# Attention filler pieces placed by running cost, and the first turn evicted by VectorE

## The edit

The function that spread pieces over the slots is removed. It gave every piece at least one slot of its own and the spare slots to the dearest pieces, wherever there were no more pieces than slots. Now every unit goes into the slot that the running sum of the units' costs points to. In attentions with two turns, the first turn's eviction is done by VectorE (behind the row maxima and slot 0) in place of ScalarE (where it stood ahead of the Exp); on TensorE slot 0 comes ahead of the first turn, slot 1 ahead of the product with V, and the second turn goes behind slot 2. With one turn the order within an iteration stays.

```diff
     def units_at(self, i, slot):
         g, q = self.items[i]
         if g == 3:
             return g, []
-        return g + 1, self.slots(g + 1).get(3 * q + slot, [])
-
-    def slots(self, g):
-        slots, pieces = 3 * (self.nq - 1), [self.units(self, g, p) for p in range(self.count(self, g))]
-        out = {}
-        if len(pieces) > slots:
-            total, done = sum(n * c for n, c in pieces), 0
-            for p, (n, c) in enumerate(pieces):
-                for u in range(n):
-                    out.setdefault(done * slots // total, []).append((p, u, n))
-                    done += c
-            return out
-        cells = [1] * len(pieces)
-        while sum(cells) < slots:
-            free = [p for p, (n, c) in enumerate(pieces) if cells[p] < n]
-            if not free:
-                break
-            cells[max(free, key=lambda p: pieces[p][0] * pieces[p][1] / cells[p])] += 1
-        at = 0
-        for p, (n, c) in enumerate(pieces):
-            for x in range(cells[p]):
-                out[at * slots // sum(cells)] = [(p, u, n) for u in part(n, x, cells[p])]
-                at += 1
-        return out
+        units = [(p, u, n, c) for p in range(self.count(self, g + 1)) for n, c in [self.units(self, g + 1, p)] for u in range(n)]
+        total, slots, done, out = sum(x[3] for x in units), 3 * (self.nq - 1), 0, []
+        for p, u, n, c in units:
+            if done * slots // total == 3 * q + slot:
+                out.append((p, u, n))
+            done += c
+        return g + 1, out
...
     for i in range(n + 2):            # attention_pe
         if i < n:
             scores_pe(k, A, i)
+            slot_pe(k, A, i, 0)
         if 1 <= i <= n and A.turns == 2:
             turn_pe(k, A, i - 1, 0)
-        if i < n:
-            slot_pe(k, A, i, 0)
+            if i < n:
+                slot_pe(k, A, i, 1)
         if 2 <= i:
             apply_pe(k, A, i - 2)
-        if i < n:
+        if 1 <= i <= n and A.turns == 1:
+            if i < n:
+                slot_pe(k, A, i, 1)
+            turn_pe(k, A, i - 1, 0)
+        if i == 0:
             slot_pe(k, A, i, 1)
-        if 1 <= i <= n:
-            turn_pe(k, A, i - 1, A.turns - 1)
         if i < n:
             slot_pe(k, A, i, 2)
+        if 1 <= i <= n and A.turns == 2:
+            turn_pe(k, A, i - 1, 1)
...
-def turned_act(k, A, i, j):
+def turned_dve(k, A, i):
+    v, tag, nt = k.dve, A.tag, A.width(i) // 128
+    v.wait_ge("mm", (tag, "turn", i, 0))
+    v.e.tensor_copy(A.turned(i, 0)[:, 0:nt, :], k.W[3][:, 0:nt * 128].rearrange("p (t k) -> p t k", t=nt)).then_inc(
+        *v.inc("turned_dve", (tag, i, 0)))
+
+
+def turned_act(k, A, i):
     a, tag, nt = k.act, A.tag, A.width(i) // 128
-    a.wait_ge("mm", (tag, "turn", i, j))
+    a.wait_ge("mm", (tag, "turn", i, A.turns - 1))
...
     for i in range(n + 2):            # attention_act
-        if 1 <= i <= n and A.turns == 2:
-            turned_act(k, A, i - 1, 0)
         if i < n:
             weigh_act(k, A, i)
             slot_act(k, A, i, 0)
+            if A.turns == 2:
+                slot_act(k, A, i, 1)
         if 2 <= i:
             attended_act(k, A, i - 2)
-        if i < n:
+        if i < n and A.turns == 1:
             slot_act(k, A, i, 1)
-        if 1 <= i <= n:
-            turned_act(k, A, i - 1, A.turns - 1)
+        if 1 <= i <= n and A.turns == 1:
+            turned_act(k, A, i - 1)
         if i < n:
             slot_act(k, A, i, 2)
+        if 1 <= i <= n and A.turns == 2:
+            turned_act(k, A, i - 1)
...
-    for i in range(n):                # attention_dve
-        weigh_dve(k, A, i)
-        slot_dve(k, A, i, 0)
-        slot_dve(k, A, i, 1)
-        normalise_dve(k, A, i)
-        slot_dve(k, A, i, 2)
+    for i in range(n + 1):
+        if i < n:
+            weigh_dve(k, A, i)
+            slot_dve(k, A, i, 0)
+        if 1 <= i and A.turns == 2:
+            turned_dve(k, A, i - 1)
+        if i < n:
+            slot_dve(k, A, i, 1)
+            normalise_dve(k, A, i)
+            slot_dve(k, A, i, 2)
```

More of the change, by code:

```diff
@@ L2887, in turn_pe @@
     if j:
-        pe.wait_ge("turned_act", (tag, i, 0))
+        pe.wait_ge("turned_dve", (tag, i, 0))
     elif i:
-        pe.wait_ge("turned_act", (tag, i - 1, A.turns - 1))
+        pe.wait_ge("turned_act", (tag, i - 1))
     for x in range(A.width(i) // 128):
@@ L2893, in turn_pe @@
     ins.then_inc(*pe.inc("mm", (tag, "turn", i, j)))
-def turned_act(k, A, i, j):
+def turned_dve(k, A, i):
[4 more added lines that the diff above has]
+def turned_act(k, A, i):
     a, tag, nt = k.act, A.tag, A.width(i) // 128
-    a.wait_ge("mm", (tag, "turn", i, j))
-    a.e.activation(A.turned(i, j)[:, 0:nt, :], k.W[3][:, 0:nt * 128].rearrange("p (t k) -> p t k", t=nt), ACT.Copy).then_inc(
-        *a.inc("turned_act", (tag, i, j)))
+    a.wait_ge("mm", (tag, "turn", i, A.turns - 1))
+    a.e.activation(A.turned(i, A.turns - 1)[:, 0:nt, :], k.W[3][:, 0:nt * 128].rearrange("p (t k) -> p t k", t=nt), ACT.Copy).then_inc(
+        *a.inc("turned_act", (tag, i)))
 def apply_pe(k, A, i):
@@ L2907, in apply_pe @@
     c0, dv = (q % 4) * 128, A.dv
-    for j in range(A.turns):
-        pe.wait_ge("turned_act", (tag, i, j))
+    if A.turns == 2:
+        pe.wait_ge("turned_dve", (tag, i, 0))
+    pe.wait_ge("turned_act", (tag, i))
     if q == 0 and g:
```

## The computation

```python
def diff_core(q, k, v, lam):                       # 4 heads, two maps each, d = 64
    s = einsum('bqhid,bkhid->bhiqk', q, k) * (DA ** -0.5)
    p = softmax(s, axis=-1)
    w = p[:, :, 0] - lam * p[:, :, 1]
    return einsum('bhqk,bkhd->bqhd', w, v)

def mla_core(qn, qr, kn, kr, v):                   # 8 heads, d = 64 + 32
    s = (einsum('bqhd,bkhd->bhqk', qn, kn) + einsum('bqhd,bkd->bhqk', qr, kr)) * MLA_SCALE
    return einsum('bhqk,bkhd->bqhd', softmax(s, axis=-1), v)

def window_gqa(...):                               # 8 query heads, 2 key heads, d = 64
    s_c, s_b = q @ context keys, where(ok, q @ keys of 3 blocks of 128, NEG_INF)
    p = softmax_with_sink(concatenate([s_c, s_b]), sink)
    return p_c @ context values + p_b @ block values

for l in range(2):
    u, uc = normed and modulated latent and context
    ya, ya_c = diff_attention(..., ctx_out)        # ctx_out = l < 1: context queries in layer 0 only
    yb, yb_c = mla(..., ctx_out)
    yw, yw_c = window_gqa(..., ctx_out)
    ...
```

## Where the time went without the edit

| | |
|---|---|
| median of 3 runs | 5474.58 us (5466.75 to 5479.94) |
| the profiled execution | 5479.94 us, span 5478.6 us, granted clock 0.951 |
| TensorE matmuls busy | 4942.2 us, 90% of the span |
| VectorE / ScalarE / GpSimd busy | 57% / 35% / 21% |
| chain that ended last | TensorE 75%, VectorE 10%, ScalarE 7% |
| scores of the latent attention (two turns) | 2696.5 to 2851.5 us and 4351.3 to 4476.6 us |
| scores of the differential attention (one turn) | 3010.6 to 3180.7 us and 4588.8 to 4724.3 us |
| scores of the windowed attention (two turns) | 3362.6 to 3445.4 us and 4860.0 to 4950.1 us |

### One profiled run, no edit

One profiled execution on the slowest core, in us unless ns is written; L12 is line 12 of the kernel. 1 busy time (PEld: TensorE's weight loads), 2 busy tenths in 40 slices (PEclk: granted clock), 3 DMA queues, 4 the chain that ended last, 5 costly groups with the idle time before them and its releaser, 6 DMA issues.

```text
span 5478.6 us, 67230 instructions
## 1 busy us (share of the span) xinstructions
PE 4942.2 (90%) x27217; PEld 4153.0 (76%) x27217; DVE 3122.6 (57%) x5388; ACT 1909.0 (35%) x2822; POOL 1176.5 (21%) x1003
## 2 busy tenths in 40 slices
PE   7998899965899999999789988979999799899999
PEld 7887777754788888888667776768888667777787
DVE  5444455579767777775444555555444544444545
ACT  3445522223733333333341423313222343333333
POOL 1111100025644545442120002200000120021000
PEclk8999999987999999999899999999999899999999
DMA  3111023412588888884103012121111101112221
GB/s 151 52 53 63 24 100 125 152 40 76 228 276 303 305 301 301 303 284 167 55 24 124 28 70 75 61 113 62 58 63 62 44 24 67 39 48 93 78 98 71
DMA packets 157444, 638.39 MB, mean 117 GB/s; under 512 B 12384, under 2 KB 62577, under 8 KB 106321
## 3 DMA queue, kind: packets, MB, share of 16 engines
q1 hardware_dynamic: 112528, 467.97, 24.1%
q0 software_dynamic: 42528, 162.98, 8.5%
q10 hardware_dynamic: 2080, 3.15, 0.2%
HBM read 597.35 MB, written 36.70 MB: 116 GB/s over the span
## 4 chain that ended last, share of the span: by engine, by line
PE 75%; DVE 10%; ACT 7%; issue 3%; DMA 3%; POOL 2%; DVEq 0%; SPq 0%; ACTq 0%; POOLq 0%
PE banks L234 63%; PE banks L2793 2%; PE banks L2892 1%; PE banks L2798 1%; DVE cols L2824 1%; ACT P L2842 1%; PE banks L2919 1%; PE banks L962 1%; DVE raw L499 1%; DVE prod L499 1%; PE banks L355 1%; PE banks L2092 1%; PE banks L308 1%; DMA X<-ctxT_in 1%; PE banks L894 1%
## 5 line engine op out<-in xcount | busy, mean ns | idle before, releaser
L234 PE MATMUL banks<-UH,spl1H 128*128 128x512 f32 (+1 forms) x1600 | 591.6, 370 | 46.6 <-issue 16.7
L196 DVE TENSOR_TENSOR spl0L<-raw,spl0H 128x2048 fp32r<-128x2048 f32 (+3 forms) x171 | 370.9, 2169 | 424.2 <-ACT spl0H L181 377.9
L234 PE MATMUL banks<-UL,spl1H 128*128 128x512 f32 (+1 forms) x1600 | 583.3, 365 | 0.0
L234 PE MATMUL banks<-UH,spl1L 128*128 128x512 f32 (+1 forms) x1600 | 582.4, 364 | 0.0
L196 DVE TENSOR_TENSOR spl1L<-raw,spl1H 128x2048 fp32r<-128x2048 f32 (+1 forms) x170 | 379.2, 2231 | 344.4 <-ACT spl1H L181 341.4
L234 PE MATMUL banks<-UH,spl0H 128*128 128x512 f32 (+2 forms) x1184 | 434.0, 367 | 41.1 <-issue 12.7
L181 ACT ACTIVATE spl1H<-raw 128x2048 fp32r<-128x2048 f32 (+1 forms) x170 | 313.5, 1844 | 440.5 <-PE banks L234 280.8
L181 ACT ACTIVATE spl0H<-raw 128x2048 fp32r<-128x2048 f32 (+3 forms) x171 | 306.2, 1790 | 422.7 <-PE banks L234 202.0
L234 PE MATMUL banks<-UL,spl0H 128*128 128x512 f32 (+2 forms) x1184 | 427.9, 361 | 0.0
L234 PE MATMUL banks<-UH,spl0L 128*128 128x512 f32 (+2 forms) x1184 | 427.2, 361 | 0.0
L234 PE MATMUL banks<-UpH,spl0H 128*128 128x384 f32 (+1 forms) x1072 | 370.7, 346 | 44.2 <-issue 23.0
(11 more groups left out here) (477 smaller groups left out, 11560.9 us busy)
## 6 DMA issues: line engine op xcount, KB each, us to landing
raw<-uT_in SPq DMA_DIRECT2D x64, 1024.0 KB
raw<-ev_in SPq DMA_DIRECT2D x64, 1024.0 KB
raw<-up_in SPq DMA_DIRECT2D x44, 1024.0 KB
raw<-ada_in SPq DMA_DIRECT2D x40, 1024.0 KB
gd<-stage SPq DMA_DIRECT2D x12, 2048.0 KB, 6.6
gt<-gd SPq DMA_DIRECT2D x32, 768.0 KB, 7.3
side<-ada_in SPq DMA_DIRECT2D x24, 1024.0 KB, 6.6
raw<-gate_in SPq DMA_DIRECT2D x24, 1024.0 KB
```

The lines of the kernel that those rows point to most:

```text
L196: v.e.tensor_tensor(s.l[:, 0:w], k.raw[j % RAW][:, 0:w], s.h[:, 0:w].bitcast(F32), ALU.subtract).then_inc(*v.inc("w_lo", j))
L234: ins = pe.e.matmul(out, x, y, start=start and i == 0 and j == 0, stop=stop and i == n - 1 and j == 2)
```

## A guess before measuring

TensorE was taken to bound the attention stages. About 25 us lost in differential stages less 15 won in two-turn stages gave 10 us slower: 5484 us, range 5461 to 5505.

## Timing with the edit

Change in run time: +0.79%.

| kernel | median | ratio to before, 95% interval |
|---|---|---|
| before | 5472.99 us (5466.75 to 5479.94) | |
| changed | 5516.11 us (5510.39 to 5517.95) | 1.0079 (1.0066 to 1.0091) |

The account below looks back on a forecast made before the run.

Parts of the forecast that it names:

- Differential stages, 22 to 28 us lost: Differential attentions: filler pieces newly sharing slots and one bank stall TensorE, 17 plus some 14 us, partly replacing present stalls.
- The second of two rotations, forecast to wait 3.5 us in five places: Differential groups where both rotations share a slot directly behind scores: five TensorE stalls of some 3.5 us, 17 us.
- only the idle time can change: TensorE in the attention stages: no matmul added or removed, so only its idle time, some 10 to 14%, can change.
- Two-turn stages, 12 to 20 us won: Stages with two turns: eviction on VectorE frees the Exp; 16 us plus neighbouring waits for norms and evictions.
- the 16 us taken for it: Windowed stages: half of TensorE's 11.4 and 20.4 us waits for the Exp, as weight loads and matmuls were counted together.
- The strongest way to the other side: Stalls let ScalarE and VectorE catch up, later waits shrink by as much; only the 15 us gain remains, 5460 us.

## Review

### Why the prediction was wrong

The forecast was 5484 us, 10 us slower, as the sum of about 25 us lost in the differential attentions and 15 won in those with two turns. Measured were 43 us slower (36 to 50 by the interval). The main cause is the new placing in the differential stages: filler pieces that follow each other closely through one bank stall TensorE, and its matmuls run slower behind the stalls. With the old placing put back there alone the kernel took 5495.93 us, 17 us over the kernel before and not 43, so that placing carries some 26 us (24.0 by the lengths of the two stages). This loss was forecast. The other 17 us were lost in the stages with two turns, where 15 were to be won.

- **Differential stages, 22 to 28 us lost: right in size, in part by luck.** They grew by 16.4 and 7.5 us, 23.9 together, and the stalls stand where they were forecast. The second of two rotations, forecast to wait 3.5 us in five places, waited 2.56 us in each of them, where it had waited 0.70 to 1.22, and the projection behind it often waited less than before. So the stalls were priced too high: TensorE's idle time grew by 14.5 us in the two stages (10.6 and 3.8), not by 22 to 28. The other 9.4 us are slower matmuls (busy 5.8 us more in layer 0, 3.7 in layer 1), and the prediction had said that only the idle time can change. The two errors cancelled. The slower matmuls belong to the placing: with the old one put back there the busy times were 152.9 and 127.4 us, as before the change (152.7 and 127.5), and not 158.5 and 131.1. TensorE's granted clock fell to 0.50 behind waits of 1.54 and 2.69 us and stayed there from 3079 to 3084 us. The Trainium skill says in "TensorE: Matmul & The Clock Gate", section "What's actually happening", that the throttled clock is the default and that activity releases it; this trace agrees, with 0.50 behind the waits and 1.00 again in the stretch from 3085 us.

- **Two-turn stages, 12 to 20 us won: this step failed.** They lost 13.2 us (windowed stages +13.4 and +0.1, latent -3.7 and +3.4). The wait for the Exp did go, as the prediction said, and it was even larger than the 16 us taken for it: that figure halved 11.4 and 20.4 us, and the 11.4 covered only part of the stage. Over the whole windowed stages the scores' matmuls alone had waited 11.8 and 9.9 us for the Exp, and 0.5 and 0.4 were left. But the step counted only the wait that was removed. VectorE's copy stands behind the masks and maxima of the next item, TensorE's second turn waits for it, and the next scores stand behind that turn: in the windowed stages the second turns waited 19.5 and 15.7 us for it. A wait was exchanged for a longer one on the same path. With the copy done twice the kernel took 46 us more in its one execution, so the copy does lie on the path. In all three pairs of kernels that differ only in which engine does this eviction, VectorE made the windowed stages longer (by 8.6 and 4.0, 8.4 and 7.4, 3.7 and 4.0 us) and the latent ones shorter (by 8.4 and 6.3, 4.8 and 4.9, 8.8 and 12.9).

- **Where the eviction did win, the new order took it back.** With the eviction alone moved, order and placing as before, the kernel took 5476.24 us, ratio 0.9998 (0.9989 to 1.0008): the latent stages won 8.4 and 6.3 us, the windowed ones lost 8.6 and 4.0. With the new order as well (old placing) it took 5484.49 us, 8.5 us over the kernel before: the latent stages, 152.5 and 128.8 us under the old order, took 158.9 and 138.1, while the windowed ones came down from 133.9 and 102.8 to 129.7 and 98.8 (the latter at a higher granted clock, 0.98 against 0.95). With the new placing the new order cost as much, 43.1 against 32.5 us. The product with V had stood between slots 0 and 1; now only the transposes do, and pieces that share one bank follow each other more closely. TensorE's waits for pieces in the latent stage of layer 1 rose from 10.6 to 17.0 us. The waits are shown; that the missing product between the slots makes them is argued from the order of the instructions, and ScalarE's order changed with TensorE's. The prediction named that change of order nowhere in its sum.

- **The remainder.** 26 us for the placing in the differential stages and 8.5 for eviction and order leave 8.6 us (7.8 by the lengths of the stages) in the two-turn stages. The prediction had no term for the new placing there, and with the placing alone these stages got no longer (6.8 us shorter together), so the loss needs the eviction or the new order beside it; the runs don't settle which. Most of it is the windowed stage of layer 0 (129.7 us with the old placing, 138.7 with the new). There VectorE once did a weight split ahead of the eviction, and the second turn waited 6.03 us; pieces waited 6.3 us for rotations. But with the eviction put ahead of slot 0 the stage took 141.3 us: the rotations and the norm were late instead. It took 137.6 us even with the eviction back on ScalarE. That this share is one of VectorE's queue as a whole is likely and not shown; which of its orders would serve this stage best was not tried.

- **The strongest way to the other side** was that later waits would shrink by as much as the stalls cost. They did not: with the placing alone the kernel took 5496.94 us, 21 us over the kernel before.

### What to carry to other kernels

An operation moved to a less busy engine takes its place in that engine's order: before a wait is counted as won, follow the new chain around the loop (here scores, maxima, eviction, turn, scores) and look whether it is shorter than the old one. A change of order on the bounding engine needs its own term, too: what stands between two users of one bank may hide the eviction between them. Both terms are needed for each kind of stage, as the same move won 8.4 us in one and lost 8.6 in another. And price a stall with the stretch behind it: here the clock stayed low for 5 us after the engine had work again.

### What was not expected of the hardware

The waits ahead of a fall of the clock were short and broken up: behind 1.54 us and 2.69 us of idle time with 1.12 us of matmuls between them, the granted clock was 0.50. In that stretch matmuls of 256 columns followed each other at 0.21 us (3079.82, 3080.04, 3080.25 us), and at 0.12 us a little later (3084.93, 3085.05, 3085.17). In layer 1 the granted clock was 0.50 from 4677 to 4680 us, behind 2.56 and 2.19 us of idle time with 1.13 us of matmuls between them. Behind a single wait it differed: with 2.56 us ahead of a rotation its mean was 0.63 in the 4 us from 3039 us and 1.00 in the 3 us from 3154; a wait of 1.97 us that ended at 3088.36 left it at 1.00.
